# The low part of a weight chunk computed by VectorE and GpSimd, a column block each

**Trace summary.** One profiled execution on the slowest core, in us unless ns is written; L12 is line 12 of the kernel. 1 busy time (PEld: TensorE's weight loads), 2 busy tenths in 40 slices (PEclk: granted clock), 3 DMA queues, 4 the chain that ended last, 5 costly groups with the idle time before them and its releaser, 6 DMA issues.

```text
span 3652.3 us, 69343 instructions
## 1 busy us (share of the span) xinstructions
PE 3496.9 (96%) x28292; PEld 3156.8 (86%) x28292; DVE 1678.3 (46%) x2689; ACT 983.7 (27%) x1552; POOL 71.9 (2%) x87
## 2 busy tenths in 40 slices
PE   7999999999999989888999999999999999999998
PEld 7988887888788778678989999989998999889998
DVE  4466565655665666346333242424232424333345
ACT  4222222222222232224222222222222222332123
POOL 1000000000000000002000000000000000000000
PEclk9999999999999999999999999999999999999999
DMA  5576987889698969653424343434343434443333
GB/s 181 150 221 208 286 261 240 249 262 295 208 279 264 283 214 301 200 187 125 151 83 159 95 154 95 156 96 146 101 141 105 138 114 131 162 136 108 107 127 122
DMA packets 472191, 642.86 MB, mean 176 GB/s; under 512 B 35649, under 2 KB 294850, under 8 KB 468738
## 3 DMA queue, kind: packets, MB, share of 16 engines
q1 hardware_dynamic: 407122, 565.91, 49.5%
q10 hardware_dynamic: 64336, 72.24, 5.9%
q0 software_dynamic: 416, 0.28, 0.1%
HBM read 566.09 MB, written 70.65 MB: 174 GB/s over the span
## 4 chain that ended last, share of the span: by engine, by line
PE 53%; DVE 2%; issue 1%; ACT 1%; DMA 1%; ACTq 1%; SPq 0%; POOL 0%; DVEq 0%; POOLq 0%
PE low_banks L988 45%; PE high_banks L988 6%; PE high_banks L991 1%; DMA area<-in_cache_v 1%; DVE WL L1548 0%; SPq L933 0%; ACT WH L1268 0%; ACTq L1425 0%; DVE XL L1553 0%; ACTq L1424 0%; ACT XH L1268 0%; DVE area L1570 0%; DVE area L1854 0%; ACT area L1268 0%; POOL area L2009 0%
## 5 line engine op out<-in xcount | busy, mean ns | idle before, releaser
L988 PE MATMUL low_banks<-XH,WH 128*128 128x288 f32 (+2 forms) x6656 | 1541.2, 309 | 45.2 <-DVE XL L1553 21.0
L988 PE MATMUL low_banks<-XH,WL 128*128 128x288 f32 (+2 forms) x6656 | 1457.2, 297 | 0.0
L988 PE MATMUL low_banks<-XL,WH 128*128 128x288 f32 (+2 forms) x6656 | 1454.8, 296 | 0.0
L988 PEld LDWEIGHTS low_banks<-XH,WH 128*128 128x128 f32 x6656 | 1084.3, 190 | 168.1 <-issue 117.9
L988 PEld LDWEIGHTS low_banks<-XL,WH 128*128 128x128 f32 x6656 | 1086.3, 190 | 0.0
L988 PEld LDWEIGHTS low_banks<-XH,WL 128*128 128x128 f32 x6656 | 1085.9, 190 | 0.0
L1548 DVE TENSOR_TENSOR WL<-WR,WH 128x1024 fp32r<-128x1024 f32 x436 | 531.4, 1219 | 790.8 <-ACT WH L1268 785.9
L1268 ACT ACTIVATE WH<-WR 128x1024 fp32r<-128x1024 f32 x436 | 461.7, 1059 | 1208.2 <-PE low_banks L988 899.5
L988 PE MATMUL high_banks<-area 128*32 128x128 f32 (+6 forms) x6768 | 642.0, 375 | 33.8 <-DMA area<-in_cache_v 9.6
L988 PEld LDWEIGHTS high_banks<-area 128*32 128x32 f32 (+2 forms) x6768 | 321.3, 130 | 237.7 <-issue 214.3
L1644 DVE STREAM_TRANSPOSE area<-area 128x512 f32<-128x512 f32 x512 | 343.0, 699 | 215.0 <-DMA area<-in_cache_k 171.1
(11 more groups left out here) (122 smaller groups left out, 924.4 us busy)
## 6 DMA issues: line engine op xcount, KB each, us to landing
area<-in_cache_k SPq DMA_DIRECT2D x512, 256.0 KB, 5.8
area<-in_cache_v SPq DMA_DIRECT2D x512, 256.0 KB, 5.0
WR<-in_w_in_ret SPq DMA_DIRECT2D x200, 512.0 KB, 3.6
WR<-in_w_in_attn SPq DMA_DIRECT2D x136, 512.0 KB, 6.0
out<-area ACTq DMA_DIRECT2D x73, 512.0 KB, 3.0
WR<-in_w_out_ret SPq DMA_DIRECT2D x68, 512.0 KB, 3.4
area<-in_state_ret SPq DMA_DIRECT2D x64, 512.0 KB, 5.7
WR<-in_w_out_attn SPq DMA_DIRECT2D x32, 512.0 KB, 5.9
```

Source lines behind the costliest of these rows:

```text
L988: return nc.tensor.matmul(out, a, b, start=start, stop=stop, skip_group_check=True)
```

**Old kernel.**

- median of 3: 3662.31 us (3660.17 to 3668.34)
- profiled execution, its time / its span: 3654.1 us / 3652.3 us
- TensorE (PE) busy: 3496.9 us, 96%
- VectorE (DVE) busy: 1678.3 us, 46%
- ScalarE (ACT) busy: 983.7 us, 27%
- GpSimd (POOL) busy: 71.9 us, 2%
- mean granted TensorE clock: 0.986 of full

**Task.**

```python
proj = h @ w_in            # h: (rows, 2048); w_in: (2048, 8192) in layer 0, (2048, 12288) in layer 1
q, k, v, g = ...           # slices of proj, one head after another
...
gated = of.reshape(b, s, DA_WIDTH).astype(g.dtype) * jax.nn.silu(g)
return gated @ w_out       # w_out: (2048, 2048) in layer 0, (4096, 2048) in layer 1
```

**Patch.** WL of a chunk is computed in two instructions. VectorE takes columns 0 to 127 of each of the four row blocks, GpSimd columns 128 to 255. GpSimd's half has its own semaphore, `w_lo_right`. TensorE waits for it ahead of the first tile of column block 1 of each chunk; the load that overwrites the raw chunk waits for both halves. The slots, the order of stages and ScalarE's part stay.

```diff
--- before.py
+++ after.py
@@ -101,7 +101,7 @@
     if k == "load_x":
         return {f"gated_in{a['part']}": 16}
     if k in ("split_w", "split_x", "split_s"):
-        return {"w_hi": 1, "w_lo": 1}
+        return {"w_hi": 1, "w_lo": 1, **({"w_lo_right": 1} if k == "split_w" else {})}
     if k == "project":
         return {a["full"]: 1} if a["full"] else {}
     if k == "evacuate":
@@ -878,7 +878,7 @@
         SP_NAMES = [n for n in sem_names if "_in" in n]
         ACT_NAMES = [n for n in sem_names if "_out" in n] + ["w_hi", "exp_ready", "e_rows", "pv_drained", "y_sq", "y_scaled", "x_sq", "x_scaled_act", "x_hi",
                                                             "proj0_drained", "proj1_drained"]
-        POOL_NAMES = ["o_rstd", "s_rstd", "y_rstd", "x_rstd", "x_weighed"]
+        POOL_NAMES = ["w_lo_right", "o_rstd", "s_rstd", "y_rstd", "x_rstd", "x_weighed"]
         DVE_NAMES = [n for n in sem_names if n not in PE_NAMES + SP_NAMES + ACT_NAMES + POOL_NAMES]
 
         block = ctx.enter_context(nc.Block())
@@ -898,6 +898,7 @@
 
             def load_w(g, slot, w, row, col):
                 sp.wait_ge(sem["w_lo"], c.before("w_lo"))
+                sp.wait_ge(sem["w_lo_right"], c.before("w_lo_right"))
                 sp.dma_start(WR[:, slot, :, :], weights[w][:, row:row + CH, col:col + 256]).then_inc(sem[f"w_in{slot}"], 16)
 
             def load_gated(g, part, kt, row, width, layer, after=None):
@@ -990,9 +991,14 @@
             def tr(out, a, n=128):
                 return nc.tensor.matmul(out, a, ident[0:n, 0:n], start=True, stop=True, is_transpose=True, skip_group_check=True)
 
+            right_done = [0]
+
             def project(g, slot, k, cb, kt, opens, new_chunk, new_x, after_sums, pieces, start, stop, full, drained):
                 if new_chunk:
                     pe.wait_ge(sem["w_lo"], c.before("w_lo"))
+                    right_done[0] = c.before("w_lo_right")
+                if cb and k == 0:
+                    pe.wait_ge(sem["w_lo_right"], right_done[0])
                 if new_x:
                     pe.wait_ge(sem["x_lo"], c.before("x_lo"))
                 if after_sums:
@@ -1545,7 +1551,8 @@
 
             def split_w(g, slot):
                 dve.wait_ge(sem["w_hi"], c.done("w_hi"))
-                v.tensor_tensor(WL[:, slot, :, :], WR[:, slot, :, :], WH[:, slot, :, :].bitcast(f32), SUB).then_inc(sem["w_lo"], 1)
+                left = (slice(None), slot, slice(None), slice(0, 128))
+                v.tensor_tensor(WL[left], WR[left], WH[left].bitcast(f32), SUB).then_inc(sem["w_lo"], 1)
                 dve.wait_ge(sem["w_lo"], c.done("w_lo"))
 
             def split_x(g, part, kt, width):
@@ -1965,6 +1972,12 @@
                 for n, v in enumerate((lambda_q1, lambda_k1, lambda_q2, lambda_k2)):
                     pool.dma_start(lamv[:, n * 128:(n + 1) * 128], v.partition_broadcast(128)).then_inc(const_in, 16)
 
+            def split_w(g, slot):
+                pool.wait_ge(sem["w_hi"], c.done("w_hi"))
+                pool.wait_ge(sem["w_used"], c.before("w_used"))
+                right = (slice(None), slot, slice(None), slice(128, 256))
+                nc.gpsimd.tensor_tensor(WL[right], WR[right], WH[right].bitcast(f32), SUB).then_inc(sem["w_lo_right"], 1)
+
             def rsqrt(out, a, name, R=128, n=1):
                 nc.gpsimd.tensor_tensor(out, a, power[0:R, 0:n], ALU.pow).then_inc(sem[name], 1)
 
@@ -2008,7 +2021,7 @@
                     pool.wait_ge(sem["xt_full"], c.after(freed, "xt_full"))
                 nc.gpsimd.tensor_tensor(xn[0:R, t % 2, :], xt[0:R, t, :], norm_row[0:R, :], MUL).then_inc(sem["x_weighed"], 1)
 
-            run(pool, c, dict(load_consts=load_consts, pv=pv, sample_sq=sample_sq, ret_rstd=ret_rstd, y_rstd=y_rstd, y_group=y_group, x_sq=x_sq, x_weigh=x_weigh))
+            run(pool, c, dict(split_w=split_w, load_consts=load_consts, pv=pv, sample_sq=sample_sq, ret_rstd=ret_rstd, y_rstd=y_rstd, y_group=y_group, x_sq=x_sq, x_weigh=x_weigh))
 
 
 _INS = ["x_prompt", "x_sample", "cache_k", "cache_v", "page_table", "state_ret", "norm_pre_attn", "w_in_attn",
```

**After the run.** Change in run time: +1.1%.

The changed kernel takes 3706.14 us, the median of four runs (3699.47 to 3709.66), against 3661.42 us before. The ratio is 1.011, 95% interval 1.0093 to 1.0128: it is slower, and the time lies above the forecast range. The profiled execution has a span of 3703.2 us, against 3652.3 us.

What follows compares the result with a forecast made beforehand. The prediction took TensorE, 96% busy, to bound the kernel; gains of 7 + 3 + 4 us less 7 us given back made 7 us, so 3655 us, 8 times in 10 between 3638 and 3675 us.

Steps and rivals of the forecast that it cites:

- One more wait of TensorE per chunk is free: TensorE's matmul pairs in steady projections: an added wait per chunk should cost nothing when the right half is ready.
- A shorter wait for VectorE's half returns some 7 us: TensorE's 12 waits for WL, 13.6 us: left half ready 0.6 us earlier, returning 7 us.
- Shorter waits for XL: TensorE's 9 waits for XL, 21.0 us in all: 0.3 us less each, returning 3 us.
- The 4 us expected from VectorE's other results in attention: In attention, VectorE's other results that TensorE awaits come a little sooner, returning some 4 us.
- The change takes 0.6 us per chunk off VectorE, 265 us in all: Half of each 1219 ns subtraction leaves VectorE, for 436 chunks; most lies in layer one, where nothing waits for it.
- GpSimd's half takes 1.3 to 1.8 us: GpSimd's 512-column operation: a quarter of 5244 ns for 2048 columns is 1.3 us, up to 1.8 with a fixed part.
- The right half is ready long before TensorE needs it: GpSimd's half ready as before or 0.5 us later, while TensorE needs it four tiles, 3.1 us, later.
- Contention gives back 7 us: Both engines reading and writing together, and weight loads waiting for the slower half, delaying cache loads, cost 7 us.
- the way to the slow side: In attention, mutual slowing costs VectorE 0.1 us net per split over 150 chunks: 3677 us; slower by over 0.2%: chance 0.16.

**Why the prediction was wrong.**

The measured slowdown of 44.7 us has two causes of about the same size. The first is GpSimd's queue. The right half of a chunk stood behind thirteen small loads of constants that GpSimd issues in the same queue, and which hold it for 26.7 us. TensorE waited 20.3 us for that half, came back at a granted clock of 0.50, the lower of its two levels, for 3 us, and between two chunks the kernel lost 25.0 of the 44.7 us. With VectorE computing both halves of the nine chunks concerned, and GpSimd the right half of all others, the kernel took 3673.6 us instead of 3706.14, and the step was gone. (In that kernel VectorE also gets ahead of GpSimd in nearly all chunks, so the 32.5 us are not the queue's alone.) The second cause is that GpSimd and VectorE shut each other out: with these loads issued by SyncE in both kernels, so that GpSimd's queue is free, GpSimd's half still cost 24.4 us (3698.14 against 3673.73 us).

Point by point:

- One more wait of TensorE per chunk is free. Right: with both waits and both halves on VectorE the kernel took 3656.65 us against 3665.38 before.
- A shorter wait for VectorE's half returns some 7 us. With both halves on VectorE, left first, the kernel gained 8.7 us, but the wait itself went only from 13.6 to 9.9 us, so the size is right in part by luck. In the changed kernel the wait grew to 21.8 us, since VectorE's half took 1173 ns on the mean and not half of 1219.
- Shorter waits for XL, the low part of the input, return 3 us. Wrong: these waits stayed, 21.0 us before, 21.2 us after, 21.7 us with both halves on VectorE. The 4 us expected from VectorE's other results in attention were not measured by themselves.
- The change takes 0.6 us per chunk off VectorE, 265 us in all. Wrong: 19.9 us (531.4 to 511.5). The instruction alone takes 0.69 us, but 1.8 us when GpSimd starts first.
- GpSimd's half takes 1.3 to 1.8 us. Right: 1.29 us ahead of VectorE, 1.80 behind it, mean 1462 ns. In three chunks it took 2.1 to 3.4 us.
- The right half is ready long before TensorE needs it. This is the step that failed first. It held for all chunks but those behind the loads of constants. The forecast counted the half's duration, from the time when the high part is ready, and asked only what GpSimd's arithmetic costs; it did not walk down GpSimd's queue to see what stands ahead of the new work. The description of the kernel before, too, gave GpSimd only powers and weighings and left these loads out. The list of GpSimd's instructions before showed them with means of 0.54 to 0.73 us each, and 25.5 us of idle time between them put down to "issue". That idle time is not free: nothing else of the queue ran in it. Nor would the trace before have shown the collision by its times, as GpSimd had run ahead and issued them from 39.0 us on; with a half of each chunk to compute it reached them at 61.98 us.
- Contention gives back 7 us. The mechanism was named, its size was wrong: in place of 7 us, the two kernels with the constants on SyncE differ by 24.4 us. Contention was also named as the way to the slow side, with 15 us over attention.

Two rows tell the second cause from a mere slowdown of a shared path: the winner loses nothing, and the loser stands for 1.1 us (0.69 to 1.82) or 0.5 us (1.29 to 1.80). The Trainium skill, page "SBUF — State Buffer", section "SBUF: two separate sides", says that VectorE with two inputs in SBUF and GpSimd reading SBUF hold one shared pair of ports by turns, as an exclusive lock and not as a split bandwidth, and that the one that starts first has it for its whole instruction. The trace agrees, in both orders: of the chunks in which the two start within 0.15 us of each other, VectorE's half takes 1.81 us at the median where GpSimd starts first, and GpSimd's 1.79 us where VectorE does. Forcing GpSimd's half behind VectorE's gained 11.4 us (3698.14 to 3686.77, both with the loads on SyncE), so the collision of the two halves is a part. The rest, 13.0 us (3686.77 against 3673.73), lies in GpSimd's half over VectorE's next instructions and, argued and not tested, in loads that start later because the weight load waits for the slower half; these two were not separated.

The two sizes fit together roughly. The trace gives 25.0 us for the held queue, the pair of kernels with the loads on SyncE leaves 20.3 us for it (44.7 - 24.4). If the 8.7 us that two halves with a wait for each gain on VectorE alone are also in the changed kernel, which no run shows by itself, the shutting out costs 28 to 33 us before that gain is taken off (44.7 - 25.0 + 8.7, and 24.4 + 8.7). With VectorE nearly always first it was 17 us (3673.6 against 3656.65).

Most of the loss lies in the early work: 41.2 of the 50.9 us between the two traces come before chunk 190 (layer one's weights begin with chunk 168). With GpSimd's half from chunk 190 on alone, the kernel took 3655.91 us, as with none of it; but there VectorE's half was held up in only 14 of 246 chunks. In the changed kernel it was held up in 126 of them, and 9.7 us were lost after chunk 190, nearly all of it in two places. Between chunks 240 and 252 it is 4.3 us: a DMA issue on ScalarE that takes 2.73 us instead of 0.6, then a left half of 1.78 us, then a wait of TensorE of 2.5 us, and a granted clock of 0.88 and 0.95 in the two stretches of 10 us that follow. What held that issue is open. After chunk 430 it is 4.7 us, with waits of TensorE for left halves of 1.8 us. In between a chunk is ready well ahead of TensorE, and the loss does not grow.

**What to carry to other kernels.**

Before work is moved to an idle engine, read its queue in order, at the place where the new work will stand: a few descriptors that it issues itself can hold it for tens of microseconds, and "idle, issue" in its rows is time when nothing behind them runs. An idle engine also runs ahead of the others, and new work takes that lead away, so what used to be issued early comes late. Price an operation on GpSimd together with what VectorE does at that time, nearly as the sum of both for a pair like this one, and not as the longer one (0.69 and 1.29 us made 1.84). The cheaper half of such a change may be all of it: two instructions on the same engine with a wait for each gained 0.2% here with no second engine at all.

**What the runs showed of the hardware that was not expected.**

- Two such subtractions of 512 columns a partition, one on each engine, end 1.84 us after the first of them starts (median of the 282 close pairs), in either order, against 0.69 + 0.68 us for both on VectorE one after the other. The pair is slower than VectorE alone.
- Who gets ahead turns on hundredths of a microsecond: the two start 0.02 to 0.04 us apart in the rows shown, and with one more wait ahead of GpSimd's instruction VectorE's half took 1.7 us or more in 5 chunks instead of 154.
- Not every instruction of VectorE pays. In the changed kernel 74 of its transposes of the keys ran beside a half on GpSimd and took 689 ns on the mean, and those clear of it 701 ns; nine operations on 512 columns with an input in PSUM took 695 ns beside it, and those clear of it 695 ns. Of 40 scalings of 512 columns from SBUF to SBUF, the eight that fell beside GpSimd's half took 1401 ns and the others 481 ns.
- Thirteen small loads held GpSimd's queue for 26.7 us, 33.9 us in the kernel before, and SyncE's for 8 us. Moving them to SyncE made the kernel before 8 us slower. In its trace 8.7 us are lost between chunks 9 and 11, where the next weight load stands behind them in that queue.
